# Modulation sums and compression products with the operands' roles exchanged on TensorE

## The edit

The modulation sum exchanges its operands: each block of 128 columns of the split sums (high, then low) becomes the stationary operand, and two columns of ones (`ones_r`) stream past it, so that a block's sums land in PSUM with one output per partition, twice. `pick`, the move on ScalarE and the transposes (`turn`) go; VectorE collects straight from the bank, and for the end of a sublayer it does so, with the forming of gains and gates, before its work on the last output chunk instead of after it. In the compression the first product exchanges its operands too: blocks of 128 hidden columns of the weight are stationary and the 30 columns stream, in four chains of 16, and Gelu reads their banks; two copies and four transposes go. What else the diff holds (constants, signals, buffers that are no longer needed) is left out here.

```diff
@@ -301,6 +300,7 @@
         self.ones = sb("ones", [P, P])
         self.eps = sb("eps", [P, 1])
+        self.ones_r = sb("ones_r", [P, 2], F32R)
...
@@ -700,8 +699,7 @@
             pool.dma_start(self.w[l], d["w_mods"][l]).then_inc(chip.mod_first[l].sem, 16)
         nc.gpsimd.memset(chip.ones[:, :], 1.0)
-        in_order(pool, chip.pool_step, nc.gpsimd.memset(self.pick[:, :].bitcast(F32), 0.0))
-        nc.gpsimd.memset(self.pick[:, ROWS - 1:ROWS].bitcast(F32), 1.0)
+        nc.gpsimd.memset(chip.ones_r[:, :].bitcast(F32), 1.0)
         nc.gpsimd.memset(chip.eps[:, :], EPS)
...
@@ -862,39 +858,24 @@
         c, nc = self.chip, self.chip.nc
         pe.wait_ge(self.halved.sem, self.halved.at(d + 1))
+        for n in range(self.blocks):
+            at = 2 * self.blocks * d + 2 * n
+            out = c.bank[6 + (d < self.early)][:, at:at + 2]
+            b = slice(n * P, (n + 1) * P)
+            nc.tensor.matmul(out, self.hi[:, b], c.ones_r[:, :], start=True, stop=False)
+            last = nc.tensor.matmul(out, self.lo[:, b], c.ones_r[:, :], start=False, stop=True)
+        last.then_inc(self.summed.sem, 1)
+
+    def collect(self, dve, lo, hi):
+
+        c, nc = self.chip, self.chip.nc
+        dve.wait_ge(self.summed.sem, self.summed.at(hi))
         for g in range(self.groups):
-            row = self.groups * d + g
-            pick = self.pick[:, ROWS - 1 - row:2 * ROWS - 1 - row]
-            out = c.bank[6 + (d < self.early)][0:ROWS, :]
-            final = d in (self.early - 1, self.n - 1) and g == self.groups - 1
-            nc.tensor.matmul(out, pick, self.hi[:, g * 512:(g + 1) * 512], start=(d in (0, self.early) and g == 0), stop=False)
-            last = nc.tensor.matmul(out, pick, self.lo[:, g * 512:(g + 1) * 512], start=False, stop=final)
-        last.then_inc(self.summed.sem, 1)
-
-    def move(self, act, upto):
-
-        c, nc = self.chip, self.chip.nc
-        act.wait_ge(self.summed.sem, self.summed.at(upto))
-        nc.scalar.activation(self.rows[:, :], c.bank[6 + (upto == self.early)][0:ROWS, :], ACT.Copy).then_inc(self.moved.sem, 1)
-
-    def turn(self, pe, upto):
-
-        c, nc = self.chip, self.chip.nc
-        pe.wait_ge(self.moved.sem, self.moved.at(1 if upto == self.early or not self.early else 2))
-        for k in range(4):
-            last = nc.tensor.transpose(c.bank[6 + (upto == self.early)][:, k * ROWS:(k + 1) * ROWS],
-                                       self.rows[:, k * P:(k + 1) * P], c.ident[0:ROWS, 0:ROWS])
-        last.then_inc(self.turned.sem, 1)
-
-    def collect(self, dve, lo, hi):
-
-        c, nc = self.chip, self.chip.nc
-        dve.wait_ge(self.turned.sem, self.turned.at(1 if hi == self.early or not self.early else 2))
-        for g in range(self.groups):
-            src = c.bank[6 + (hi == self.early)][:, 0:4 * ROWS].rearrange("p (u b d g) -> p g d u b", u=2, b=2, g=self.groups)
+            src = c.bank[6 + (lo < self.early)][:, 2 * self.blocks * lo:2 * self.blocks * hi].rearrange("p (d g u b x) -> p d g u b x",
+                                                                                    g=self.groups, u=2, b=2, x=2)[:, :, g, :, :, 0]
             dst = c.mod_sums[:, self.first + 2 * lo:self.first + 2 * hi, 2 * g:2 * g + 2]\
                 .rearrange("p (d u) b -> p d u b", u=2)
-            last = nc.vector.tensor_copy(dst, src[:, g, lo:hi])
+            last = nc.vector.tensor_copy(dst, src)
         in_order(dve, c.dve_step, last)
...
@@ -1003,8 +984,6 @@
                 if work and u % NS == 3 and d:
                     work.sum(pe, d - 1)
-            if self.gate_first and n0 == 0:
-                work.turn(pe, work.early)
             for n in range(KT):
...
@@ -1020,8 +999,6 @@
                 if work and n % 4 == 3 and n // 4 < more and not final:
                     work.sum(pe, d - 1)
-        if work:
-            work.turn(pe, work.n)
...
@@ -1040,15 +1017,11 @@
                 if work and j == 1 and d:
                     work.round(act, d - 1)
-                if self.gate_first and n0 == 0 and u == 13:
-                    work.move(act, work.early)
             if n0 + nh == FT:
                 self.then.warm(act)
             for n in range(KT):
                 if n0 + nh == FT and n:
                     self.then.square(act, n - 1)
-                if work and n0 + nh == FT and n == KT - 1:
-                    work.move(act, work.n)
                 units.round(act, 0, u0 + 2 * nh + n + 2)
...
@@ -1084,11 +1057,14 @@
                     units.subtract(dve, 0, u0 + u + 2, [1])
             if self.gate_first and n0 == 0:
-                work.collect(dve, 0, work.early)
+                work.collect(dve, 0, KT // 4)
                 finish_mod(chip, dve, 0, 2, 3)
             for n in range(KT):
                 if n0 + nh == FT and n >= 2:
                     self.then.gather(dve, n - 1)
+                if work and n0 + nh == FT and n == KT - 1:
+                    work.collect(dve, KT // 4 if self.gate_first else 0, work.n)
+                    self.finish(dve)
                 units.subtract(dve, 0, u0 + 2 * nh + n + 2, [0])
...
@@ -1099,9 +1075,6 @@
                 if n // 4 < more:
                     work.accumulate(dve, d0 + nh // 2 + n // 4, n % 4)
-        if work:
-            work.collect(dve, KT // 4 if self.gate_first else 0, work.n)
-            self.finish(dve)
...
@@ -1724,16 +1696,11 @@
             pe.wait_ge(chip.gated.sem, chip.gated.at(1))
             for n in range(2):
-                for j in range(16):
-                    mm = nc.tensor.matmul(chip.bank[n][0:2 * NCB, 0:256], blk[n][:, j, :], w1[n][:, j, :],
-                                          start=(j == 0), stop=(j == 15))
-                mm.then_inc(chip.product.sem, 1)
-            for n in range(2):
-                pe.wait_ge(chip.moved.sem, chip.moved.at(n + 1))
                 for m in range(2):
-                    mm = nc.tensor.transpose(chip.bank[2 + n][:, 32 * m:32 * m + 2 * NCB], raw[n][0:2 * NCB, m * P:(m + 1) * P],
-                                             chip.ident[0:2 * NCB, 0:2 * NCB])
-                mm.then_inc(chip.turned.sem, 1)
+                    for j in range(16):
+                        mm = nc.tensor.matmul(chip.bank[2 * n + m][:, 0:2 * NCB], w1[n][:, j, m * P:(m + 1) * P],
+                                              blk[n][:, j, :], start=(j == 0), stop=(j == 15))
+                    mm.then_inc(chip.product.sem, 1)
             pe.wait_ge(chip.silu_done.sem, chip.silu_done.at(4))
...
@@ -1761,23 +1728,20 @@
         def _(act):
             for n in range(2):
-                act.wait_ge(chip.product.sem, chip.product.at(n + 1))
-                nc.scalar.activation(raw[n][0:2 * NCB, :], chip.bank[n][0:2 * NCB, 0:256], ACT.Copy).then_inc(chip.moved.sem, 1)
-            for n in range(2):
-                act.wait_ge(chip.turned.sem, chip.turned.at(n + 1))
                 for m in range(2):
-                    nc.scalar.activation(hid[n][:, m, :], chip.bank[2 + n][:, 32 * m:32 * m + 2 * NCB], ACT.Gelu_apprx_tanh,
+                    act.wait_ge(chip.product.sem, chip.product.at(2 * n + m + 1))
+                    nc.scalar.activation(hid[n][:, m, :], chip.bank[2 * n + m][:, 0:2 * NCB], ACT.Gelu_apprx_tanh,
                                          bias=chip.col(("b_cmp_k", "b_cmp_v")[n], m, 1)).then_inc(chip.silu_done.sem, 1)
-            act.wait_ge(chip.product.sem, chip.product.at(3))
+            act.wait_ge(chip.product.sem, chip.product.at(5))
             nc.scalar.activation(kc[:, 0:NCB], chip.bank[4][:, 0:NCB], ACT.Copy)
             nc.scalar.activation(vc[0:NCB, :, :].rearrange("p a b -> p (a b)"), chip.bank[5][0:NCB, 0:P], ACT.Copy).then_inc(chip.copied.sem, 1)
             act.wait_ge(chip.maxed.sem, chip.maxed.at(1))
             nc.scalar.activation(sc, sc, ACT.Exp).then_inc(chip.exped.sem, 1)
-            act.wait_ge(chip.turned.sem, chip.turned.at(3))
+            act.wait_ge(chip.turned.sem, chip.turned.at(1))
             for b in range(4):
                 nc.scalar.activation(ptc[0:NCB, 2 * b:2 * b + 2, :].rearrange("p a b -> p (a b)"), chip.bank[b][0:NCB, :], ACT.Copy)
-    for sig, n in ((chip.gated, 1), (chip.scored, 1), (chip.maxed, 1), (chip.exped, 1), (chip.probs, 1), (chip.product, 3),
-                   (chip.silu_done, 4), (chip.copied, 1), (chip.turned, 3), (chip.moved, 2)):
+    for sig, n in ((chip.gated, 1), (chip.scored, 1), (chip.maxed, 1), (chip.exped, 1), (chip.probs, 1), (chip.product, 5),
+                   (chip.silu_done, 4), (chip.copied, 1), (chip.turned, 1)):
         sig.passed(n)
```

More of the change, by code:

```diff
@@ L35 @@
 LAYER_UNITS = N_MOD * KT // 2
-ROWS = 32
 MOD_UNITS = LAYERS * LAYER_UNITS + 6 * KT // 2
@@ L324, in __init__ @@
         self.mod_rounded, self.mod_split = sig("mod_rounded"), sig("mod_split")
-        self.mod_moved, self.mod_turned = sig("mod_moved"), sig("mod_turned")
         self.root4, self.rstd4 = sb("root4", [P, 4]), sb("rstd4", [P, 4])
```

(8 more changed lines are left out.)

## What the kernel has to compute

```python
def mod_norm(x, m, i, g):
    return rms_norm(x, g) * (1 + m[:, 3 * i + 1, None]) + m[:, 3 * i, None]

def ffn_sublayer(x, m, i, g, w1, w2):
    return x + HALF_STEP * m[:, 3 * i + 2, None] * swiglu(mod_norm(x, m, i, g), w1, w2)
...
        m = (jax.nn.silu(c) @ w_mod[l] + b_mod[l]).reshape(B, N_MOD, D_MODEL)
        mc = (jax.nn.silu(c_ctx) @ w_mod[l] + b_mod[l]).reshape(1, N_MOD, D_MODEL)
...
def _compress(kraw, pe, w1, b1, w2):
    ...
    blk = blk.transpose(0, 1, 3, 2, 4).reshape(B, ncb, G, CMP_LEN * DH)
    return jax.nn.gelu(blk @ w1 + b1) @ w2
...
        mod = jax.nn.silu(c) @ w_ada[l] + b_ada[l]
```

## Where the time went without the edit

| | |
|---|---|
| median of 3 runs (lowest, highest) | 3101.22 us (3098.89, 3101.26) |
| the profiled execution: its time, its span | 3101.26 us, 3099.5 us |
| TensorE matmuls | 2884.9 us busy, 93% of the span, 15682 |
| TensorE weight loads | 2422.1 us busy, 78%, 15682 |
| VectorE | 2186.3 us busy, 71%, 4187 |
| ScalarE | 1235.7 us busy, 40%, 2282 |
| GpSimd | 369.4 us busy, 12%, 413 |
| mean granted TensorE clock | 0.954 |

### One profiled run, no edit

How to read it: one execution, slowest core, us unless ns; L and a number is a source line. 1 busy time by engine, 2 the same in 40 slices (tenths; PEclk the granted TensorE clock), 3 DMA queues, 4 the chain that set the end, 5 groups by cost and what they waited for, 6 DMA issues and landing times. The chain is left out here.

```text
span 3099.5 us, 46116 instructions
## 1 busy us (share of the span) xinstructions
PE 2884.9 (93%) x15682; PEld 2422.1 (78%) x15682; DVE 2186.3 (71%) x4187; ACT 1235.7 (40%) x2282; POOL 369.4 (12%) x413
## 2 busy tenths in 40 slices
PE   7999999999999999999999997596479999999997
PEld 4888878567888778887859996376368999999997
DVE  2999994559898975657466664365997777777775
ACT  2323243443232332224354453153125555444554
POOL 0111116001111100100400000000473000000000
PEclk9999999999999999999999998798559999999999
DMA  5555443133545444544415556023003655666563
GB/s 233 177 176 203 170 142 102 34 109 136 197 173 194 178 162 143 185 142 148 130 49 170 180 175 216 0 69 109 1 0 96 188 185 187 186 186 188 184 189 115
DMA packets 107703, 449.94 MB, mean 145 GB/s; under 512 B 11952, under 2 KB 12592, under 8 KB 94256
## 3 DMA queue, kind: packets, MB, share of 16 engines
q1 hardware_dynamic: 93744, 347.46, 35.2%
q0 software_dynamic: 13824, 100.67, 8.6%
HBM read 447.04 MB, written 1.05 MB: 145 GB/s over the span
## 5 line engine op out<-in xcount | busy, mean ns | idle before, releaser
L178 DVE TENSOR_TENSOR weight_lo<-weight_ring,weight_hi 128x512 fp32r<-128x512 f32 x1272 | 945.5, 749 | 530.8 <-ACT weight_hi L171 515.8
L171 ACT ACTIVATE weight_hi<-weight_ring 128x512 fp32r<-128x512 f32 x1272 | 800.8, 632 | 1164.4 <-PE bank L257 1163.5
L255 PE MATMUL bank<-operand_hi,weight_hi 128*128 128x256 f32 (+1 forms) x3168 | 1039.4, 328 | 24.0 <-DVE operand_lo L592 13.0
L256 PE MATMUL bank<-operand_lo,weight_hi 128*128 128x256 f32 (+1 forms) x3168 | 1034.7, 327 | 0.0
L257 PE MATMUL bank<-operand_hi,weight_lo 128*128 128x256 f32 (+1 forms) x3168 | 1034.5, 327 | 0.0
L255 PEld LDWEIGHTS bank<-operand_hi,weight_hi 128*128 128x128 f32 x3168 | 603.7, 191 | 91.8 <-issue 21.4
L256 PEld LDWEIGHTS bank<-operand_lo,weight_hi 128*128 128x128 f32 x3168 | 603.9, 191 | 54.6
L257 PEld LDWEIGHTS bank<-operand_hi,weight_lo 128*128 128x128 f32 x3168 | 603.8, 191 | 50.8
L850 DVE SCALAR_TENSOR_TENSOR extension_ffn<-extension_ffn,silu_c 128x512 f32<-128x512 f32 x532 | 388.7, 780 | 1.7
L255 PE MATMUL bank<-hidden_hi_ffn,weight_hi 128*128 128x512 f32 (+1 forms) x704 | 256.6, 364 | 4.0 <-DVE arena L1095 4.0
L256 PE MATMUL bank<-hidden_lo_ffn,weight_hi 128*128 128x512 f32 (+1 forms) x704 | 255.3, 363 | 0.0
(11 more groups left out here) (260 smaller groups left out, 2740.1 us busy)
## 6 DMA issues: line engine op xcount, KB each, us to landing
weight_ring<-in_ffn SPq DMA_DIRECT2D x272, 512.0 KB, 3.6
weight_ring<-in_experts SPq DMA_DIRECT2D x256, 512.0 KB, 3.6
extension_ffn<-in_w_mods POOLq DMA_DIRECT2D x96, 1024.0 KB, 7.5
weight_ring<-in_w_mix SPq DMA_DIRECT2D x56, 512.0 KB, 3.6
weight_ring<-in_w_second SPq DMA_DIRECT2D x52, 512.0 KB, 4.0
extension_mixer<-in_rel_bias SPq DMA_DIRECT2D x2, 1536.0 KB, 6.8
arena<-in_x SPq DMA_DIRECT2D x1, 2048.0 KB, 9.4
arena<-in_cmp_k SPq DMA_DIRECT2D x1, 2048.0 KB, 11.8
```

The lines of the kernel that those rows point to most:

```text
L171: nc.scalar.activation(self.hi[:, g % 2, h], self.ring[:, g % NS, h], ACT.Copy).then_inc(self.rounded, 1)
L178: self.nc.vector.tensor_tensor(self.lo[:, g % 2, h], self.ring[:, g % NS, h], self.hi[:, g % 2, h].bitcast(F32), ALU.subtract).then_inc(se ...
L255: nc.tensor.matmul(out, a_hi, b_hi, start=start and n == 0, stop=False)
L256: nc.tensor.matmul(out, a_hi, b_lo, start=False, stop=False)
```

## On the chip

Slower: a run takes 1.3% more time than it did.

The changed kernel takes 3141.03 us (3140.38 to 3142.88), before 3101.24 us: 39.8 us slower, ratio 1.0131 with a 95% interval of 1.0113 to 1.0148. The profiled execution after has a span of 3138.3 us, 38.8 longer than before.

The account below looks back on a forecast made before the run. The prediction took TensorE to bound the feed-forward sublayers. Sums adding 32.5 us, less 3 for the turns and 4 for the compression, gave +26 us: 3127 us, between 3113 and 3138, slower at 0.88.

Parts of the forecast that it names:

- The main cause: Feed-forward modulation sums: 152 matmuls at 0.23 us become 608 load-bound ones at 0.111 us, adding 32.5 us.
- TensorE sets the pace there: Feed-forward sublayers: TensorE's matmuls follow without gaps, so what the sums gain or lose goes straight into the time.
- The removed turns give some 3 us: Four turns removed, each about 0.35 us of waiting and 0.43 us of transposes, return some 3 us.
- VectorE's earlier collection costs nothing: The collection's earlier place on VectorE falls under TensorE's last chunk and adds no time.
- The compression gives back 4 us: Compression: 64 passes in 16.6 us become 128 in 14.2 us; two copies and four transposes leave; 4 us less.
- The strongest way to the other side: Two-column fp32r sums take 0.055 us each, 608 cost 33 us, kernel about 3094 us; faster was given 0.07.

## Looking back

### Why the prediction was right in its direction and too small

**The main cause, predicted: 128-column loads behind which only two columns stream.** The prediction put 608 sums at the pace of their loads, 0.111 us each, in place of 152 at 0.23 us: 32.5 us more, 29.5 us net of the removed turns. The trace after shows 0.11 us from sum to sum, and 0.88 us more for the first batch of two groups. With the sums changed and the compression left as it was, the kernel took 29.5 us longer than before (3130.2 against 3100.7 us, 25 to 36 by the interval); in the trace of the whole change the stage behind the last sublayer with sums starts 30.5 us late. That the load is the price was tested: with 32 instead of 128 columns loaded for every second sum, as many matmuls and as many streamed columns, the kernel took 3118.3 instead of 3141.0 us. Those sums also filled fewer partitions of PSUM, which was not tried by itself. The Trainium skill, "TensorE: Matmul & The Clock Gate", section "LDWEIGHTS (loading the stationary operand)", puts a load at its columns divided by 1.2 GHz; for 128 columns that is an estimate of 0.107 us, and the trace agrees at the full clock (0.111 us) and not at the half (0.213 us).

**TensorE sets the pace there: right.** TensorE's busy time rose by 41.1 us and the span by 38.8; VectorE was busy 2.2 us longer, ScalarE and GpSimd less than before.

**The removed turns give some 3 us: right in kind, taken too high.** At each of the three sublayer ends the step from the last product to the next stage fell from 0.68 to 0.23 us, which is 0.45 us a turn. The turn in the middle of the first sublayer cost 0.56 us before (from the last sum to the second product behind it 1.02 us, where it is 0.46 us without a turn), so the four are worth 1.9 us. The prediction counted 0.35 us of waiting for each; that is idle time of the weight loads, during most of which the last product was still streaming. The sums themselves then come to 32.4 us by the trace (30.5 + 1.9), against 32.5 forecast.

**VectorE's earlier collection costs nothing: right as far as the runs tell.** At the three sublayer ends TensorE goes on 0.23 us after its last product, the step between any two of these products, so it does not wait for the collection. The collection was not moved by itself.

**The compression gives back 4 us: the step that failed.** Its main term was 128 passes of 0.111 us, 14.2 us. That pace was read from loads at the full clock, behind wide products, and carried to a stage of its own, though the trace before had that stage begin at a granted clock of 0.51 for 5.3 us. After the change a pass took 0.213 us and the chains 27.5 us, against 16.6 before, at a granted clock of 0.50 (1.2 GHz) from the first pass to the last. The copies and transposes did give back 2.2 us. The stage became 8.7 us longer by the traces, so the step was off by 12.7 us, which is nearly all of the 14 us between the forecast of 3127 and the measured 3141.

The cause is the clock and not the loads themselves: with the same loads, but 120 columns streamed behind each instead of 30, the granted clock went to 1.00 after 4.8 us, the passes to 0.111 us, the chains to 16.8 us and the kernel to 3126.4 us. Nor was it the idle stretch ahead of the stage: with wide products there, the chains began at 1.00, and the clock fell to 0.50 after 5.1 us of passes without a gap. The Trainium skill, "TensorE: Matmul & The Clock Gate", section "What's actually happening", says of the clock that its default is throttled "and activity releases the throttle". The traces agree for the 256-column chains before and for 120 columns; for the 30-column chains, which kept TensorE occupied for 27.5 us at 0.50, they do not, and there the measurement decides.

That the kernel with 120 columns comes close to the forecast is luck. It is 3.8 us faster than the kernel with the sums changed and the compression of before (3126.4 against 3130.2 us, with overlapping intervals), much like the 4 us forecast. But its passes took no less time than the chains of before (16.8 against 16.3 us); by the traces the copies and transposes gave 2.2 us, and the short products behind, now at the full clock, another 2.5 us.

**The strongest way to the other side**, sums at half the fp32 price (0.055 us), did not occur: at the full clock an fp32r load of 128 columns takes as long as one pass of an fp32 load, 0.111 us.

### What to carry to other kernels

Which operand is loaded and which streams decides the price of a small product: at the full clock a load of 128 columns took 0.11 us and one of 32 columns 0.03 us where two columns streamed, while beside 512 streamed columns loads of either size left the step at 0.23 us. Turning 512 streamed columns into four loaded blocks of 128 with two streamed saved four transposes and a copy at a sublayer's end, worth 0.45 us, and cost 0.88 us for a batch of two groups, in an engine that had no time to spare. And a pace read from one stage holds in another only at the same granted clock: look at the clock of the stage that is changed, before and after, since here a stage that TensorE filled with loads and 30-column streams ran its whole length of 27.5 us at 1.2 GHz.

### What was not expected of the hardware

More streaming made the compression shorter: four times the columns behind the same loads took 16.8 instead of 27.5 us, since the granted clock rose. And the clock fell from 1.00 to 0.50 in the middle of 22.6 us of passes with 30 streamed columns that followed one another without a gap. The two-column sums between the wide products of the feed-forward ran at the full clock (1.00 over the 1.8 us of the first batch).
